# A sample-attention pipeline: the turn of the combined output, the recent exponentials and one pair of maxima change places

## The diff under test

On TensorE and ScalarE the turn of the combined output and its copy move: in a slot behind the first merge and behind the large exponential; behind the slots, behind the first GLU products. The exponential of the recent scores becomes a function of its own and in a slot comes behind the second quad's key copies; the exponential of the compressed scores comes behind the first two copies of turned weights instead of between them. In the last full slot VectorE takes the maxima at the slot's end, behind the rests of y and the combination.

```diff
@@ -1897,12 +1897,12 @@
                     f, m, k, last_k = (b if 0 <= b < NB else None for b in (t, t - 1, t - 2, t - 3))
                     with_y = t == NB - 1
                     turn_and_pool(f, 0)
-                    if last_k is not None:
-                        turn_od(last_k)
                     if m is not None:
                         compress(m)
                     scores(f, 0)
                     merge(f, 0)
+                    if last_k is not None:
+                        turn_od(last_k)
                     if m is not None:
                         compressed_scores(m)
                     turn_and_pool(f, 1)
@@ -1959,11 +1959,11 @@
                     multiply(pe, job_glu, n // 2, n % 2, y_hi, y_lo, sides=sides or None)
 
                 b6, b7 = NB - 2, NB - 1
-                turn_od(NB - 3)
                 compress(b7)
 
                 pe.wait_ge(S("y_split"), 6)
                 glu(0, 0)
+                turn_od(NB - 3)
                 compressed_scores(b7)
                 turn_recent(b7)
                 glu(0, 1)
@@ -2096,12 +2096,14 @@
                     nc.scalar.copy(kcs[:, :, 0:NC_S], PS[4][:, 0:256].rearrange("p (g c) -> p g c", g=2)[:, :, 0:NC_S])
                     nc.scalar.copy(vcs[0:NC_S, :], PS[4][0:NC_S, 256:512]).then_inc(S("cv_copied"), 1)
 
-                def exps(k):
+                def exp_cache(k):
                     act.wait_ge(S("smax_ready"), k + 1)
                     if k >= 2:
 
                         act.wait_ge(S("od_ready"), k - 1)
                     nc.scalar.activation(Ss[k % 3], Ss[k % 3], ACT.Exp, bias=mx3[:, 1:2], accum_out=rs3s[k % 2][:, 1:2]).then_inc(S("p_ready"), 1)
+
+                def exp_recent(k):
                     nc.scalar.activation(Sws[k % 2], Sws[k % 2], ACT.Exp, bias=mx3[:, 2:3], accum_out=rs3s[k % 2][:, 2:3]).then_inc(S("p_ready"), 1)
 
                 def compressed_exp(m):
@@ -2136,20 +2138,19 @@
                     if m is not None:
                         gelu(m)
                     copy_keys(f, 0)
-                    if last_k is not None:
-                        copy_od(last_k)
                     if m is not None:
                         copy_compressed(m)
                     if k is not None:
-                        exps(k)
+                        exp_cache(k)
+                    if last_k is not None:
+                        copy_od(last_k)
                     copy_keys(f, 1)
                     if k is not None:
+                        exp_recent(k)
                         copy_p(k, 0)
+                        copy_p(k, 1)
                     if m is not None:
                         compressed_exp(m)
-                    if k is not None:
-                        copy_p(k, 1)
-                    if m is not None:
                         copy_recent(m)
                         copy_pc(m)
                     if k is not None:
@@ -2216,10 +2217,11 @@
 
                 b6, b7 = NB - 2, NB - 1
                 gelu(b7)
-                copy_od(NB - 3)
                 copy_compressed(b7)
                 glu_round(1)
-                exps(b6)
+                copy_od(NB - 3)
+                exp_cache(b6)
+                exp_recent(b6)
                 compressed_exp(b7)
                 copy_recent(b7)
                 copy_p(b6, 0)
@@ -2237,7 +2239,8 @@
                 copy_od(b6)
                 glu_round(4)
                 during_glu(1, 0)
-                exps(b7)
+                exp_cache(b7)
+                exp_recent(b7)
                 glu_round(5)
                 during_glu(1, 1)
                 copy_p(b7, 0)
@@ -2443,7 +2446,7 @@
                     if with_y:
                         rest_y(0)
                         rest_y(1)
-                    if m is not None:
+                    if m is not None and not with_y:
                         maxima(m)
                     keep_scores(f, 3)
                     if with_y:
@@ -2455,6 +2458,8 @@
                         rest_y(5)
                     if k is not None:
                         combine(k)
+                    if with_y:
+                        maxima(m)
 
                 def glu_rest(n):
                     rest_tile(dve, job_glu, n // 2, n % 2)
```

## What the kernel has to compute

```python
def _cmp_sel_attend(q, q_pos, kv4, pe, pool, phi, slopes):      # compressed and selected keys
    k_cmp = _compress(kv4[:, :, 0], pe[0], pool[0], phi[0])
    v_cmp = _compress(kv4[:, :, 1], pe[1], pool[1], phi[1])
    ...
    p = jax.nn.softmax(jnp.where(valid, s, NEG), axis=-1) * valid
    o_c = jnp.einsum('bgnqc,bcgd->bqgnd', p.astype(v_cmp.dtype), v_cmp)
    imp = jnp.einsum('bgnqc,cs->bgqs', p, overlap)
    ...
    _, idx = lax.top_k(imp, n_top)
    ...
    p2 = jax.nn.softmax(s2.reshape(*sh[:-2], -1), axis=-1).reshape(sh)
    o_s = jnp.einsum('bgnqks,bgqksd->bqgnd', p2.astype(vg.dtype), vg)
def _layer_sample(x, kv_past, win_buf, h_re, h_im, lw, slopes):
    ...
    o_w = _window_attend(q, pos, kvw[:, :, 0], kvw[:, :, 1], kpos, slopes)      # recent rows
    o = gates[:, :, 0, :, None] * o_c + gates[:, :, 1, :, None] * o_s + gates[:, :, 2, :, None] * o_w
    y_ssm, hr, hi = _ssm_scan(...)
    y = _merge_ffn(x, o, y_ssm, mg, w_attn_out, w_glu, w_out, g_ffn, w_gate, w_up, w_down)
```

## Baseline

| what | us |
|---|---|
| median of 3 runs | 2252.19 (2247.28 to 2254.45) |
| the profiled execution: its own time, its span | 2258.55, 2256.7 |
| TensorE busy over the span | 2116.3 (94%) |
| VectorE busy, ScalarE busy | 1085.4, 806.3 |
| 895 to 925, about one slot: TensorE, VectorE, ScalarE busy | 27.60, 15.46, 16.73 |
| 955 to 990, end of the last full slot: the same | 27.12, 20.09, 22.18 |

### One profiled run, no edit

How to read it: one execution, slowest core, us unless ns; L and a number is a source line. 1 busy time by engine, 2 the same in 40 slices (tenths; PEclk the granted TensorE clock), 3 DMA queues, 4 the chain that set the end, 5 groups by cost and what they waited for, 6 DMA issues and landing times.

```text
span 2256.7 us, 38952 instructions
## 1 busy us (share of the span) xinstructions
PE 2116.3 (94%) x15836; PEld 1972.8 (87%) x15836; DVE 1085.4 (48%) x1740; ACT 806.3 (36%) x1164; POOL 112.8 (5%) x168
## 2 busy tenths in 40 slices
PE   8999798898997689989999999999999999999997
PEld 6999787777896355569999989999999999999997
DVE  4333477843464155545564444444444444444443
ACT  5223232242343255554434333322332333233343
POOL 1000011000000112210001100000000000000011
PEclk9999898999997799999999999999999999999998
DMA  7645643443342978846445545455545554555543
GB/s 175 196 130 149 152 118 96 112 110 109 107 148 85 409 272 328 335 156 229 143 152 146 152 127 149 136 152 163 149 140 142 166 149 140 146 164 149 147 125 115
DMA packets 553109, 364.88 MB, mean 162 GB/s; under 512 B 64753, under 2 KB 528194, under 8 KB 552162
## 3 DMA queue, kind: packets, MB, share of 16 engines
q1 hardware_dynamic: 471186, 314.13, 45.3%
q10 hardware_dynamic: 80096, 41.25, 6.8%
q0 software_dynamic: 1712, 7.97, 0.9%
HBM read 345.58 MB, written 23.63 MB: 164 GB/s over the span
## 4 chain that ended last, share of the span: by engine, by line
PE 55%; issue 6%; DMA 2%; SPq 2%; DVE 2%; ACT 1%; POOL 1%; POOLq 0%; DVEq 0%; ACTq 0%
PE bank L282 52%; SPq L1627 1%; DMA arena<-in_cache_kv_dram 1%; SPq L1637 1%; DMA w_raw<-in_w_glu_dram 1%; DVE w_lo L258 1%; DMA xT<-out_dram 0%; PE bank L1819 0%; POOL ysT L1695 0%; PE bank L1794 0%; ACT w_hi L253 0%; PE bank L1784 0%; PE bank L1774 0%; PE bank L2038 0%; DVE arena L2397 0%
## 5 line engine op out<-in xcount | busy, mean ns | idle before, releaser
L282 PE MATMUL bank<-hx,w_hi 128*128 128x320 f32 x3072 | 677.3, 309 | 5.6 <-DVE w_lo L258 5.6
L258 DVE TENSOR_TENSOR w_lo<-w_raw,w_hi 128x2048 fp32r<-128x2048 f32 (+2 forms) x222 | 463.9, 2090 | 351.4 <-ACT w_hi L253 351.3
L282 PE MATMUL bank<-act,w_hi 128*128 128x320 f32 x2432 | 539.9, 311 | 4.9 <-DVE w_lo L258 4.9
L282 PEld LDWEIGHTS bank<-hx,w_hi 128*128 128x128 f32 x3072 | 514.4, 188 | 6.1 <-DVE w_lo L258 6.1
L253 ACT CAST w_hi<-w_raw 128x2048 fp32r<-128x2048 f32 (+2 forms) x222 | 385.6, 1737 | 324.8 <-PE bank L282 317.5
L282 PE MATMUL bank<-hx,w_lo 128*128 128x320 f32 x1536 | 475.2, 309 | 0.0
L282 PEld LDWEIGHTS bank<-act,w_hi 128*128 128x128 f32 x2432 | 408.2, 189 | 6.4 <-DVE w_lo L258 5.9
L282 PE MATMUL bank<-act,w_lo 128*128 128x320 f32 x1216 | 377.2, 310 | 0.0
L282 PEld LDWEIGHTS bank<-hx,w_lo 128*128 128x128 f32 x1536 | 288.9, 188 | 0.0
L663 PE MATMUL bank<-actr,half_hi 128*128 128x320 f32 x1024 | 242.5, 326 | 20.3 <-DVE half_lo L634 20.2
L282 PEld LDWEIGHTS bank<-act,w_lo 128*128 128x128 f32 x1216 | 229.6, 189 | 0.0
(11 more groups left out here) (384 smaller groups left out, 1896.9 us busy)
## 6 DMA issues: line engine op xcount, KB each, us to landing
arena<-in_cache_kv_dram SPq DMA_DIRECT2D x128, 512.0 KB, 7.0
w_raw<-in_w_gate_dram SPq DMA_DIRECT2D x44, 1024.0 KB, 5.2
w_raw<-in_w_up_dram SPq DMA_DIRECT2D x44, 1024.0 KB, 5.2
w_raw<-in_w_down_dram SPq DMA_DIRECT2D x64, 704.0 KB, 4.5
half_raw<-in_w_in_dram ACTq DMA_DIRECT2D x64, 512.0 KB, 4.2
w_raw<-in_w_in_dram SPq DMA_DIRECT2D x20, 1024.0 KB, 5.1
w_raw<-in_w_glu_dram SPq DMA_DIRECT2D x32, 512.0 KB, 5.1
w_raw<-in_w_out_dram SPq DMA_DIRECT2D x16, 1024.0 KB, 5.7
```

The source lines that it names most:

```text
L258: nc.vector.tensor_tensor(w_lo[s][:, 0:job.kt * job.width], raw[s][:, 0:job.kt * job.width], w_hi[s][:, 0:job.kt * job.width].bitcast(F32) ...
L282: mm = pe.matmul(bank[:, 0:NT], w[s][:, at:at + P], x[:, kk, :], start=first and k == 0 and m == 0, stop=final and k == job.kt - 1 and m == 2)
```

## Measured

About level: a run takes 0.29% less time than it did.

The changed kernel takes 2245.11 us (median of 20 executions, 2239.35 to 2254.82); the kernel before took 2253.15 us beside it (20 executions, 2247.28 to 2257.85). The ratio is 0.9971, with a 95% interval of 0.9962 to 0.9981: by the ratio about 6.5 us faster (4.3 to 8.6), while the two medians lie 8.0 us apart.

A forecast was written before the change was run, and what follows sets the result against it. TensorE was taken as the bound where the change acts. Slots 3 us, shorter stop behind them 3.5, slow clock 1.8, less 0.5 for late maxima, made about 8 us, hence 2244 us, range 2238 to 2250.

The forecast's parts named there:

- over 0.3%: Whole kernel: faster by over 0.3%, chance 0.63; within 0.3% had 0.31, slower by over 0.3% had 0.06.
- The tail: Behind the last slot: combination and 3.0 us of maxima leave the path; TensorE waits some 3 us, not 6.5, gaining 3.5.
- The slow clock: First 24 GLU products behind the last slot: a shorter stop spares part of the slow clock, 1.8 us more.
- The late maxima: Last full slot: later maxima delay the exponentials of slot 6, for which 0.5 us is taken back.
- The slots: Slots 3 to 7: five waits of 1.1 us go, up to 5.4 us; 3 us taken, as recent rows arrive late.
- The split exponentials: In slots: ScalarE's work up to first copied weights keeps its sum; 0.85 us wait shrinks, new wait before value products.
- The way to the slow side: ScalarE's order and late maxima lengthen TensorE's waits, about 1 us in six slots, 6 behind; near 2260 us; slower 0.06.

## Looking back

### Why the prediction came out right, and where its steps missed

**The outcome.** The forecast was 2244 us, 8 us below the kernel before, in a range of 2238 to 2250; the kernel takes 2245.11 us, 0.9971 of the kernel before. By the ratio this is 0.29% faster, at the edge of the "over 0.3%" that the prediction held the likeliest; the interval, 0.19 to 0.38%, lies on both sides of it. Most of the gain comes from behind the slots: the first GLU products no longer stand behind the combination of the last full slot and its turn (the transpose of the combined output), nor behind two maxima, and TensorE's stop there fell from 6.45 to 1.87 us. The stretch from the last merge to the second GLU block (the third group of 24 products) fell from 24.16 to 19.21 us, and with these pieces and the late maxima changed alone the kernel took 0.9980 of the time before. The rest comes from the slots: with the slots changed alone the ratio was 0.9989, with an interval that just includes no change (0.9976 to 1.0001).

**The tail, right in its mechanism, its size too small.** The prediction said that the combination and 3.0 us of maxima leave the path to the first GLU products, and that TensorE would wait some 3 us there instead of 6.5. It waits 1.87 us, and no longer for VectorE but for ScalarE's gelu, which the sum had not looked at; the products start 6.07 us behind the last merge instead of 10.76, a gain of 4.7 us instead of 3.5. Both moves have a part: with the maxima alone put back in front of the last rests of y the products started 7.79 us behind the merge, so the turn brings 3.0 us and the late maxima 1.7 on top. The maxima moved without the turn were not run. In the profile after, the combination ends at 976.75 us and the compression starts at 975.02, so with the turn left ahead of it the compression would have started some 1.7 us later (an estimate from these two times).

**The slow clock, a term too large and not to be read from one profile.** The prediction took 1.8 us from a shorter stop, as the first 24 GLU products had run in 5.32 us and the next 24 in 3.52. After the change they took 3.94 us, 1.4 us less. But other executions with the same 1.87 us stop, which differ from it only in the slots or in the order of loads, had these 24 products take 3.6, 5.1 and 5.4 us, counted to the next piece of work; with the stop of 6.5 us three kernels had 5.6, 4.7 and 4.8. The averages, with 4.1 us for the change itself, are 4.6 against 5.0 us. The term was worth about 0.5 us, not 1.8; even that is less than the spread on either side, and one profile could not show it.

**The late maxima, the wrong cause.** The prediction took 0.5 us back because later maxima would delay the exponentials of slot 6. A delay came, 0.73 us ahead of the turned weights, but with the maxima put back early it was 0.73 us too. The chain that ended last shows the cause: ScalarE now copies the turned output ahead of those exponentials, and the turn stands behind the first GLU products, so copy, exponentials and the copy of the recent keys line up behind them. From the end of the first 24 products to the second GLU block it takes 9.01 us instead of 7.80, and 9.00 with the maxima early: 1.2 us lost, to the turn's move, where the prediction had 0.5 for the maxima.

**The slots, right that a part of the gain would be lost, and to what; the part was larger.** The prediction counted five waits of 1.1 us, 5.4 us, and took 3 us of that because the recent rows already came 0.42 us late in one slot; in fact they were late in two, by 1.15 us in another. Between the two profiles of before and after the slots gave 3.0 us, over all profiles with the same loads 1.9 us on average. The loss is shown by an experiment: with the recent rows loaded ahead of the last four pages instead of behind them, a slot took 29.55 us before the change and 28.41 us after it, 5.8 us over five slots. So 3 to 4 us of the change went into a wait for rows that leave the loading queue last, behind sixteen pages. The changed kernel with that load order took 2231.18 us, 0.9914 of the kernel before; half of the wait for the same rows in slot 1, 10.4 us, went too, and some of the slow clock behind it. The Trainium skill, page "DMA: Bandwidth & Descriptors", section on queues, rings and completion order, says that a DMA engine takes the descriptors of one ring in order. The trace fits this: the rows issued at 913.35 to 915.01 us behind sixteen pages were what TensorE waited for until 923.02. The queue of SyncE in the changed kernel (start, duration, instruction):

```profile
895.28 18.02 SPq L1637 DMA_DIRECT2D arena<-in_cache_kv_dram  x16
913.35 1.13 SPq L1645 DMA_DIRECT2D xT<-in_state_win_dram  x1
914.53 0.44 SPq L1649 DMA_DIRECT2D xT<-out_dram  x1
915.01 0.29 SPq L1650 DMA_DIRECT2D xT<-out_dram  x1
```

**The split exponentials, worth more than nothing.** The prediction had ScalarE's work up to the first copied weights keep its sum, and a wait only move from the turned weights to the value products. It does move, from 0.85 + 0.20 us to 0.48 + 0.54. But without the split the two waits would have grown: with early recent rows and both exponentials kept together, ahead of the key copies, they were 1.20 + 0.18 us and a slot took 28.78 us. So the turn brings 0.77 us a slot, not the 1.1 of its wait, and the split with its order of copies the other 0.37. The way to the slow side that the prediction named, ScalarE's new order making TensorE wait longer than the waits that go, did not come: in a slot the two waits stayed at about 1.0 us, and behind the slots 0.73 us came where 4.6 us went.

**The sum.** That the number came so close is in part luck, as the errors partly cancel. In the pair of profiles the tail's start gave 4.7 us instead of 3.5, the clock some 1.4 instead of 1.8, the slots the forecast 3.0, and 1.2 us instead of 0.5 were lost behind the first 24 products: some 8 us in all, as forecast. Over all profiles with the same stop the start gave 5.1 us on average, the clock 0.5 and the slots 1.9, with the same 1.2 lost: 6.3 us, close to the 6.5 us of the ratio and less than the forecast 8.

### What to carry to other kernels

When a wait of the bounding engine is taken away, look at the load that was already late by a little in some turns of the loop: here it came to be late in all of them, and the load with the nearest deadline belonged ahead of those needed later. Moving an instruction to where its input is long ready also moves what the other engines do behind it; the new order of ScalarE's queue, with the same sum of work, made 0.37 of the 1.14 us that a slot gained. Behind a pipeline's last turn, list what the next stage waits for and move all else behind it, on every engine that has a part in it.

### What the runs showed of the hardware that was not expected

TensorE's granted clock behind a short stop is not set by the length of the stop alone. Stretches of three kernels, one execution of each: from the last merge to the first GLU product, then the first 24 GLU products (stretch, its length, TensorE busy and instructions, granted clock, share of DMA, GB/s); first the changed kernel:

```profile
970.67:976.74 6.07, 4.09 (x42) 0.81 1.10 361
976.74:980.87 4.13, 4.13 (x26) 0.86 1.02 410
```

then the tail changed alone:

```profile
970.46:975.76 5.30, 3.32 (x42) 0.99 1.04 342
975.76:980.86 5.10, 5.10 (x27) 0.67 1.01 368
```

then the maxima put back in front:

```profile
968.76:976.55 7.79, 4.44 (x43) 0.71 1.09 392
976.55:982.77 6.22, 6.22 (x25) 0.54 0.91 312
```

A granted clock between 0.5 and 1.0 is a mixture of the two levels, 1.2 and 2.4 GHz. In the first two TensorE stopped for the same 1.87 us; in one the clock fell ahead of the compression (0.81 in the first stretch) and came back within the 24 products, in the other it fell only about as the products began (0.99, then 0.67). With early recent rows, behind the same stop, it did not fall at all (1.00 in both stretches), and the 24 products took 3.60 us. The third stopped for 1.87 and 1.36 us and ran nearly all 24 products at the lower level (0.54). The Trainium skill, page "TensorE: Matmul & The Clock Gate", Part 1, says that the number of slow products at the start of one kernel differs from run to run. Behind a stop within a kernel the traces show the like: the same 24 products took 3.6 to 5.4 us behind the same stop, in four kernels that differ elsewhere.
